# The 16 branch-gate slabs with both activation halves in one 512-column matmul

## The diff under test

The gate slabs use `wide_slab`: w_hi times both halves of the activation in one matmul of 512 columns into a whole bank, w_lo times the high half into its lower 256 columns. The two halves of the bank then have to be added: ScalarE copies the upper half to `gates`, VectorE adds the lower half to it, and the product with the norm factor follows as an operation of its own.

```diff
@@ tensor
-                column_slab(n, n % SLOTS, half(GATE_BANK[c % 2], 0))
+                wide_slab(n, n % SLOTS, bank[GATE_BANK[c % 2]])
@@ scalar
                 if c and c % 2 == 0:
                     gates_out(c - 2)
+                act.wait_ge(slab_done, n + 1)
+                nc.scalar.activation(gates[:, c, :], half(GATE_BANK[c % 2], 1), ACT.Copy).then_inc(g_low, 1)
                 next_hi(n)
@@ vector
-                dve.wait_ge(slab_done, n + 1)
-                times(gates[:, c, :], half(GATE_BANK[c % 2], 0), rB[:, :]).then_inc(g_taken, 1)
+                dve.wait_ge(g_low, c + 1)
+                nc.vector.tensor_tensor(gates[:, c, :], half(GATE_BANK[c % 2], 0), gates[:, c, :], ALU.add
+                                        ).then_inc(g_taken, 1)
                 dve.wait_ge(g_taken, c + 1)
+                times(gates[:, c, :], gates[:, c, :], rB[:, :]).then_inc(g_normed, 1)
+                dve.wait_ge(g_normed, c + 1)
 
                 nc.vector.tensor_scalar(gates[:, c, :], gates[:, c, :], span(vec, V_BGATE + c, 1), -87.0, ALU.add,
                                         ALU.max).then_inc(g_scaled, 1)
```

## The computation

```
h = _rmsnorm(x, g_mix)
...
o_a = _stick_breaking_attention(sb_q, sb_k, sb_v)      # 8 heads
o_b = _diff_attention(q1, q2, k1, k2, vh, lam)          # 4 heads
...
gates = jax.nn.sigmoid(jnp.einsum('bsd,de->bse', h, w_gate) + b_gate)   # 1024 -> 2048
gates = gates.reshape(b, s, N_BRANCH, D_MODEL)
br_a = jnp.einsum('bsc,cd->bsd', o_a, w_branch_a)
br_b = jnp.einsum('bsc,cd->bsd', o_b, w_branch_b)
merged = gates[:, :, 0] * br_a + gates[:, :, 1] * br_b
x = x + jnp.einsum('bsd,de->bse', merged, w_out)
```

## The kernel as it stood

| what | value |
|---|---|
| time, median of 3 | 1009.96 us (1009.61 to 1009.97) |
| span of the profiled execution | 1007.6 us |
| PE (TensorE matmul) busy | 993.9 us, 99% |
| DVE (VectorE) busy | 714.1 us, 71% |
| ACT (ScalarE) busy | 607.8 us, 60% |
| the chain that ended last | PE 90%, DVE 5%, ACT 2% |
| granted TensorE clock | 9 of 10 or more in every slice |

### Profiler output for the unedited kernel

How to read it: one execution, slowest core, us unless ns; L and a number is a source line. 1 busy time by engine, 2 the same in 40 slices (tenths; PEclk the granted TensorE clock), 3 DMA queues, 4 the chain that set the end, 5 groups by cost and what they waited for, 6 DMA issues and landing times.

```text
span 1007.6 us, 19765 instructions
## 1 busy us (share of the span) xinstructions
PE 993.9 (99%) x7214; PEld 923.4 (92%) x7214; DVE 714.1 (71%) x1360; ACT 607.8 (60%) x1094; POOL 59.6 (6%) x79
## 2 busy tenths in 40 slices
PE   8999999999999999999999999999999999999997
PEld 8999989999999999989999999999989999999996
DVE  4668987776666668666496666668977686666665
ACT  5677785575555556565475555557768675555553
POOL 3011110120000002000020000002200010000000
PEclk9999999999999999999999999999999999999999
DMA  7743445466555554433545556564665456565631
GB/s 292 273 149 110 153 145 187 148 206 190 176 181 186 183 189 159 157 127 127 167 146 188 187 187 187 187 187 127 203 194 191 146 167 188 187 187 187 187 125 43
DMA packets 50904, 174.05 MB, mean 173 GB/s; under 512 B 6304, under 2 KB 8864, under 8 KB 50720
## 3 DMA queue, kind: packets, MB, share of 16 engines
q1 hardware_dynamic: 49664, 172.12, 52.9%
q10 hardware_dynamic: 1184, 1.18, 0.6%
HBM read 169.86 MB, written 1.05 MB: 170 GB/s over the span
## 4 chain that ended last, share of the span: by engine, by line
PE 90%; DVE 5%; ACT 2%; DMA 1%; issue 1%; SPq 0%; DVEq 0%; ACTq 0%
PE bank L426 89%; DVE w_lo L1485 2%; PE bank L647 1%; DVE a_pair L1504 1%; DMA stage<-slab_dram 1%; DVE xT L1515 1%; DVE arena L1478 0%; ACT w_hi L1032 0%; ACT a_pair L1067 0%; DVE soft_s L1566 0%; ACT soft_p L1124 0%; ACT w_hi L1016 0%; DVE tmp L1478 0%; DVE tmp L1712 0%; DVE arena_r L1485 0%
## 5 line engine op out<-in xcount | busy, mean ns | idle before, releaser
L426 PE MATMUL bank<-a_pair,w_hi 128*128 128x256 f32 (+1 forms) x1992 | 537.8, 342 | 2.8 <-DVE w_lo L1485 2.7
L426 PE MATMUL bank<-a_pair,w_lo 128*128 128x256 f32 x1488 | 417.6, 282 | 0.0
L1485 DVE TENSOR_TENSOR w_lo<-stage,w_hi 128x1024 fp32r<-128x1024 f32 (+2 forms) x322 | 387.4, 1211 | 8.4 <-ACT w_hi L1016 3.5
L426 PEld LDWEIGHTS bank<-a_pair,w_hi 128*128 128x128 f32 x1992 | 343.4, 190 | 48.6 <-DVE w_lo L1485 4.0
L426 PE MATMUL bank<-arena_r,w_hi 128*128 128x256 f32 x1792 | 328.8, 284 | 0.4 <-DVE arena_r L1485 0.2
L426 PEld LDWEIGHTS bank<-arena_r,w_hi 128*128 128x128 f32 x1792 | 278.4, 191 | 5.6 <-DVE arena_r L1485 1.4
L426 PEld LDWEIGHTS bank<-a_pair,w_lo 128*128 128x128 f32 x1488 | 283.1, 190 | 0.0
L426 PE MATMUL bank<-arena_r,w_lo 128*128 128x256 f32 x896 | 252.7, 283 | 0.0
L1016 ACT ACTIVATE w_hi<-stage 128x1024 fp32r<-128x1024 f32 x192 | 202.4, 1055 | 33.4 <-PE bank L426 33.4
L1032 ACT ACTIVATE w_hi<-stage 128x1024 fp32r<-128x1024 f32 (+2 forms) x126 | 128.0, 1026 | 79.5 <-PE bank L426 69.7
L426 PEld LDWEIGHTS bank<-arena_r,w_lo 128*128 128x128 f32 x896 | 171.0, 191 | 0.0
(11 more groups left out here) (185 smaller groups left out, 674.8 us busy)
## 6 DMA issues: line engine op xcount, KB each, us to landing
stage<-slab_dram SPq DMA_DIRECT2D x319, 512.0 KB, 4.2
con<-con_dram SPq DMA_DIRECT2D x1, 1153.5 KB, 10.6
xT<-xT_dram SPq DMA_DIRECT2D x4, 256.0 KB, 5.5
arena<-arena ACTq DMA_DIRECT2D x1, 1024.0 KB, 8.9
arena<-tmp SPq DMA_DIRECT2D x32, 32.0 KB, 3.2
out_dram<-arena SPq DMA_DIRECT2D x3, 256.0 KB, 2.4
tmp<-arena SPq DMA_DIRECT2D x16, 16.0 KB
vec<-vec_dram SPq DMA_DIRECT2D x1, 213.5 KB, 11.5
```

Source lines behind the costliest of these rows:

```text
L426: return nc.tensor.matmul(out, lhsT, rhs, start=start, stop=True, skip_group_check=True)
L1485: return nc.vector.tensor_tensor(out, a, hi.bitcast(f32), ALU.subtract)
```

## On the chip

Change in run time: +1.3%.

The changed kernel takes 1023.66 us (median of 4, 1020.77 to 1024.05) against 1009.97 us before: ratio 1.0129, 95% interval 1.0115 to 1.0144. That is 13.7 us more, where 7 us were forecast, and it lies above the range of 1012.8 to 1021.0 us. The profiled execution is the fastest of the four (1020.77 us, span 1019.0 us, mean granted clock 0.993), 10.8 us above before and just inside that range; the other three took 1023.37 to 1024.05 us at 0.990 and 0.991.

The account below looks back on a forecast made before the run. TensorE was taken to set the time (99% busy, 90% of the chain). Added 3.6 + 3.5 + 1.5 us, less 0.9 us and about a microsecond of slack, gave plus 7 us: 1017.0 us, range 1012.8 to 1021.0 us.

Parts of the forecast that it names:

- Small gain on TensorE: Gate slabs' matmul stream: eight 512-column matmuls replace sixteen of 256, saving 0.06 us a slab, about 0.9 us for sixteen.
- An extra VectorE pass on a full engine: VectorE, gate slabs up to the third head's probabilities: one more pass each, some eight slabs adding about 3.6 us.
- The copy behind the sigmoid: ScalarE's upper-half copy follows an earlier gate pair's sigmoid: gate 8 and the probabilities behind it 3.5 us later.
- 1.5 us at gate 10: A knot similar to gate 8's may add some 1.5 us to the fourth head.
- a microsecond of slack: Ahead of the waits: about a microsecond taken off the added time.
- the sum: Whole kernel: 3.6 + 3.5 + 1.5, less 0.9 us of matmuls and about a microsecond of slack: plus 7 us.

## Afterwards

### Why the direction was right and the size too small

**The cause.** The change lengthens the softmax chain of the four differential heads. It runs on ScalarE and VectorE between their steps for the gate slabs, and TensorE waits for the probabilities at its end (`soft_p`). These waits went from 2.1 to 10.0 us. The added steps with the old column form of the matmuls cost 12.0 us, the 512-column form with the old consumers nothing measurable (1009.24 against 1009.62 us).

**Small gain on TensorE: right in mechanism, too small to be measured.** 0.9 us were forecast. The form alone measured 0.4 us less, within a 95% interval of 0.9986 to 1.0007 of the time of before.

**An extra VectorE pass on a full engine, 3.6 us: right in kind and near in size.** The third pass alone, without the copy on ScalarE, cost 3.4 us (1012.97 against 1009.62 us). In its profiled execution TensorE came to the third head's probabilities 2.6 us later than before (134.29 against 131.67 us), and one slab took 3.98 us with the clock down, which the forecast did not have. So the closeness of 3.4 to 3.6 is in part luck.

**The copy behind the sigmoid: right mechanism, and the term that was too small.** This is the step that failed. 3.5 us at gate 8 and 1.5 us at gate 10 were forecast, less a microsecond of slack. The copy and VectorE's wait for it alone cost 6.4 us. The wait seen at gate 8 was 3.01 us, near the forecast. Missed were gates 2, 4 and 5, where VectorE now waits for the copy as well, 2.56 us in all before it comes to gate 8. At gate 4 the copy stands behind the sigmoid, at gate 5 behind the four exponentials of the softmax; the changed kernel's VectorE timeline:

```profile
109.12 0.42 DVE L1881 TENSOR_TENSOR arena<-bank,arena 128x256 f32<-128x256 f32 x1 [0.50 <-ACT arena L1353]
...
115.06 0.42 DVE L1881 TENSOR_TENSOR arena<-bank,arena 128x256 f32<-128x256 f32 x1 [1.22 <-ACT arena L1353]
...
120.37 0.42 DVE L1881 TENSOR_TENSOR arena<-bank,arena 128x256 f32<-128x256 f32 x1 [0.84 <-ACT arena L1353]
```

Nor was there a microsecond of slack. Before, the second head's probabilities were ready at 118.52 us and TensorE came for them at 118.80 us, 0.28 us later:

```profile
117.77 0.75 DVE L1594 SCALAR_TENSOR_TENSOR soft_p<-soft_p,small 128x128 f32<-128x128 f32 x2
...
118.80 0.49 PE L647 MATMUL bank<-con,soft_p 128*128 128x128 f32 x3
```

That head had made TensorE wait for nothing; in the change it makes it wait 3.31 us (with the copy alone 1.38 us, with the third pass alone 1.85 us). TensorE's turn for the third head, its three matmuls on the probabilities, came 8.0 us later than before (139.68 against 131.67 us), where 3.6 and 3.5 less 1 us make 6.1 us; the fourth's 2.8 us later still, where 1.5 us were forecast.

Moving the copy ahead of the sigmoid took the wait at gate 8 from 3.01 to 1.10 us and left the kernel 8.8 us slower than before instead of 13.7. The intervals of the two overlap a little, but together with the wait this shows that the order, and not only the work, was paid for.

**The Trainium skill on the queue.** The Trainium skill, "PSUM — Partial Sum Buffer", section "Engine vs sequencer instructions", says that the queues of ScalarE and VectorE are strictly first in, first out. This trace agrees: gate 8's copy began at 136.37 us behind the sigmoid, though its slab was done by about 133 us, while VectorE stood idle from 133.8 to 136.8 us for want of it.

**The clock was not in the sum.** Behind waits of 3.31 and 4.00 us TensorE ran at 1.2 GHz, and two slabs took 4.4 us instead of 2.8 us, 3.2 us of TensorE's time. The first of them, behind the second head, cost nothing in the end. With TensorE kept busy by spare matmuls in its waits the clock stayed full there, and yet the third head's turn came at 139.95 us against 139.68 us in the change. With the added steps and the old column form the clock also stayed full there, and TensorE waited 5.62 us for the third head instead of 4.00 us. The second slow slab, behind the third head, did hold others up. ScalarE was through with its sigmoid and stood idle until that slab ended, and VectorE waited for the copy of gate 10:

```profile
144.84 0.38 ACT L1353 ACTIVATE arena<-bank 128x256 f32<-128x256 f32 x1 [0.84 <-PE bank L427]
...
145.25 0.42 DVE L1881 TENSOR_TENSOR arena<-bank,arena 128x256 f32<-128x256 f32 x1 [2.18 <-ACT arena L1353]
```

At full clock the slab would have ended about 1.6 us sooner and ScalarE could have come to this copy 0.84 us sooner, so an estimate from these rows is that the clock cost up to 0.8 us of the profiled execution. No run shows it: the kernel with spare matmuls (1020.68 us where the change's profiled execution took 1020.77) still had a slab of 4.12 us there. By medians that kernel lies 11.8 us above before and the change 13.7 us, with overlapping intervals, so the clock's price may be up to about 2 us and isn't settled. Three of the change's four executions have a lower mean clock and take 2.6 to 3.3 us more than the profiled one; where in them the clock fell was not seen. The Trainium skill, "TensorE: Matmul & The Clock Gate", Part 1, gives the array two clock levels, 1.2 GHz after idling and 2.4 GHz when busy. The rows agree with the two levels: 0.50 granted at 124 to 126 us and 1.00 from 128 us on.

**What stays open.** ScalarE's part (6.4 us) and VectorE's (3.4 us) make 9.8 of 13.7 us by medians. In the spans of the profiled executions they make 10.3 of 11.4 us. The 6.4 us hold some of the clock as well: with the copy alone a slab took 4.78 us behind the third head, and ScalarE stood idle 1.81 us for it. The rest fits the clock and the interplay of the two parts, but no run splits it.

### What to carry to other kernels

Before a step is added to a side engine, look at where it lands in that engine's own list, and follow every later consumer through each chain that the busy engine waits on, also those whose wait is zero today: they may have no slack (here 0.28 us). A cheap copy (0.37 us), put behind a sigmoid of 1.9 us and exponentials of 2.1 us, kept VectorE waiting 3.01 us. A saving of 0.05 us a slab in the bound engine isn't worth a pass of 0.42 us on an engine that was 94% busy from 97 to 110 us. And a stretch at half clock is priced by who waits for its end, not by its length: the same 1.6 us cost nothing behind the second head.

### What the runs showed of the hardware that was not expected

The clock fell behind shorter waits than the change's: behind 1.9 us of waiting (slab of 4.09 us with the 512-column form alone), 1.85 us (3.98 us), 1.88 us (4.44 us) and 2.09 us (3.92 us). It did not fall behind other waits of like length: 1.80 us in the kernel before and 1.78 us in the change were followed by slabs of 2.95 and 2.83 us, and in the kernel with the copy ahead, another wait of 2.09 us by one of 2.84 us. With the added steps and the old column form even a wait of 3.07 us was followed by a slab of 2.96 us at full clock. So the length of the wait alone does not say whether the clock falls; what else decides it is not shown.

The 512-column form gives TensorE hardly anything, as the forecast had read: at full clock a triple of 256-column matmuls takes 0.36 us, a 512-column one with a 256-column one 0.35 us.
